# A chunked delta-rule recurrence on eight cores: two of the three terms of its output issued ahead of the solution, and its last turn in PSUM banks of its own

## The chip, the cores and the metric

The program runs on all 8 NeuronCores of one Trainium2 chip (trn2). The metric is the device time of the slowest core in microseconds (us), the median of several executions.

## The reference, cut to what matters

One step of a decoder trunk of one layer: projections with a token shift, an RWKV-7 time mixing, a pooling mixer, gates, and a feed-forward part. What this change touches is the time mixing of 12 heads of 64 columns:

```python
def step(s, inp):                       # the state s is [value, key] for each head
    r_t, w_t, k_t, v_t, kk_t, a_t = inp
    sa = einsum('bhvk,bhk->bhv', s, -kk_t)
    s = s * w_t + sa (kk_t * a_t)^T + v_t k_t^T
    return s, einsum('bhvk,bhk->bhv', s, r_t)      # the output o
...
mean = jnp.mean(o, axis=-1); var = jnp.mean(square(o - mean), axis=-1)   # of each head
o = (o - mean) * rsqrt(var + GN_EPS) * ln_x_w + ln_x_b
bonus = sum(r * k * r_k, axis=-1) * v
o_rwkv = (o + bonus) * g                # g = sigmoid(xg) @ w_gate_up
```

The prompt has 2048 tokens; each core also takes one sample of 8 tokens with a state of its own.

## The kernel before, in words

Three phases run one after the other. Phase a projects (a tensor `s_fm` of features goes to DRAM), phase b is the recurrence, phase c the branches, the output product and the feed-forward part. Every core runs phases a and b over the whole prefix of its own 256 tokens, since the state passes from token to token; only for its own tokens does it form outputs.

Phase b goes in **turns** of one tile of 128 tokens. `turns` (called at the end of each engine's block) runs `body(t, u, n)` for t from 0 to 17, with n tokens in tile t: 128 for t < 16, 8 for the sample (t = 16) and 0 for t = 17. A tile is solved in one turn and used in the next: turn t builds the triangular matrices of tile t and inverts them, and finishes tile q = t - 1 (n2 tokens): its right side `x` (`inner`), the solution `u` (`solve`), the output (`attend`), and the state (`states`, `take_state`, `carry_state`). Outputs exist for q = 14, 15, 16 alone (`outputs`), so the change concerns turns 15, 16 and 17. Each engine's order is written out by hand, and waits on semaphores (`S[...]`) tie the engines together. At the head of a turn each engine waits for the drain of every other engine in the turn before (`begin`).

The order of a turn, by engine, where the change touches it:

- **TensorE** (PE): `inner` with the transposes between, then a loop over pairs of heads (`h0` = 0, 2, ... 10) that forms the score matrices (line 1146), into PSUM tiles `pA` and `pB`; VectorE masks them (lines 920 and 921), one head after the other. `solve` (line 1332) stands ahead of the scores of pair 2, a third of `attend` (lines 1340 to 1342: state, solution `xu[:, 1]`, values) ahead of each of the pairs 4, 6 and 8. Then come the `bonus` products (line 1161, 2 columns each), the transposes of the first level (line 1179), `states` (lines 1354 and 1356), and the levels `l` of the inversion (lines 1287, 1299, 1305), with the gate's product `gate` (line 1369) after (l, g) = (0, 1) and the output's transposes `mixed` (line 1095, and 1377 for the pooling windows) later. `attend`, `states`, `gate` and `mixed` all write the same tile `pD` (two banks of 512 columns), so each waits until the one before it has been read.
- **VectorE** (DVE): masks; at head 10 `norm_mean` (lines 1040, 1043, 1046: mean, and `oc` = o - mean); after the heads `norm_var` (line 1052) and the copy of the bonus (line 946); at level 0 `take_state` (line 1026) and `norm_apply` (line 1056); later `gate_apply` (line 1061), `finish` (lines 1067, 1071) and `scale_state` (line 1016).
- **GpSimd** (POOL): pooling windows (lines 734 to 742), the products for the bonus (line 650), bonus times values plus `lnb` (lines 654, 657), then the wait for the variance, the epsilon and the power -0.5 (lines 659, 661), only then `first_level` (line 685: what TensorE transposes at line 1179) and `low_part` (line 721), then `carry_state` (line 691: decay of the state), the product by `lnw` (line 671) and the sum with the bonus (line 674), and the keys of the next tile.
- **ScalarE** (ACT): the copies out of PSUM; among them `take` (line 853: x and u), `squares` (line 858) and its `finish` (lines 865 to 868).
- **SyncE** (SP): loads the next tile's features, stores each tile's `oT` (line 619) and, at the end, the states (lines 622, 625).

The last turn (t = 17, n = 0) has nothing of a next tile to do: `take` x, solve, all of `attend`, `norm_mean`, `states`, `take_state`, `norm_var`, the power, `carry_state`, `gate`, `norm_apply`, `lnw`, the bonus, `gate_apply`, `mixed`, `finish`, one after the other, all by way of `pD`.

## Time and profile before

| what | value |
|---|---|
| median of 3 runs | 1655.48 us (1653.92 to 1655.84) |
| the profiled execution's own time | 1655.81 us |
| span of its slowest core (core 2) | 1653.9 us |
| spans of the eight cores | 1636.7 to 1653.9 us |
| busy: PE, PEld, DVE, ACT, POOL | 84%, 77%, 62%, 41%, 25% of the span |
| mean granted TensorE clock | 0.919 to 0.929 |

PE is the TensorE matmul, PEld its weight load (it overlaps PE). A timeline row has the start, the busy time of the merged instructions, the engine, the line, the operation, output<-inputs, the shapes, the number of instructions, and in square brackets the idle time of that engine ahead of it with what released it. A fp32 matmul of the program shows as two or more instructions. Granted clock 1.0 is 2.4 GHz, 0.5 is 1.2 GHz. The profiled execution took 1655.81 us, 1.9 us more than its slowest core's span.

### The profile page before, as it was taken

The page shows a single profiled execution, that of the slowest core. Times are in us where ns is not written, and L with a number is a line of the kernel's source. Part 1 is how long each engine was busy: PE and PEld are TensorE (multiplying, and loading weights), DVE is VectorE, ACT ScalarE, POOL GpSimd, SP SyncE. Part 2 cuts the span into 40 slices and gives each one's busy share as a digit, 9 for nine tenths or more (in the row PEclk, how much of TensorE's full clock was granted, in tenths as well). Part 3 has the DMA queues.
Part 4 walks back from the last instruction along what each step waited for, and adds up shares of the span by engine and source line. Part 5 has one row for each costly group of instructions (what it writes and reads, how often), then busy time and mean ns, then how long its engine had stood idle before and what let it go on. Part 6 is the DMA issues. An engine that isn't in the chain of part 4 may idle for free. (4 is left out here: it accounts for less than half of the span.)

```text
span 1653.9 us, 31975 instructions; the slowest of 8 cores (1636.7 to 1653.9 us)
## 1 busy us (share of the span) xinstructions
PE 1393.8 (84%) x13067; PEld 1268.9 (77%) x13067; DVE 1029.6 (62%) x2020; ACT 674.2 (41%) x1268; POOL 413.8 (25%) x314
## 2 busy tenths in 40 slices
PE   6989999999568888888888888887968646899996
PEld 5989999999457777667777777776757426799996
DVE  5655555794267777776777777777662316666742
ACT  4110101233155556665565566554532103544441
POOL 2100000364034332333343333333432220100001
PEclk9989999999779999998999999999976557899998
DMA  5621222264400000000000000011001119456650
GB/s 167 180 77 47 84 69 72 61 190 146 118 22 22 23 22 23 17 6 22 23 22 22 22 22 10 14 34 36 7 1 28 31 32 301 126 160 184 199 184 27
DMA packets 87920, 117.93 MB, mean 71 GB/s; under 512 B 15392, under 2 KB 71200, under 8 KB 87648
## 3 DMA queue, kind: packets, MB, share of 16 engines
q1 hardware_dynamic: 87776, 115.88, 23.6%
q8 instruction: 106, 1.74, 0.5%
q14 instruction: 38, 0.31, 0.1%
HBM read 95.09 MB, written 20.77 MB: 70 GB/s over the span
## 5 line engine op out<-in xcount | busy, mean ns | idle before, releaser
L63 PE MATMUL a_pp<-a_xh,a_wh 128*128 128x384 f32 (+2 forms) x824 | 264.4, 321 | 16.5 <-DVE a_wl L182 12.1
L64 PE MATMUL a_pp<-a_xl,a_wh 128*128 128x384 f32 (+2 forms) x824 | 262.4, 319 | 0.0
L65 PE MATMUL a_pp<-a_xh,a_wl 128*128 128x384 f32 (+2 forms) x824 | 262.4, 318 | 0.0
L955 DVE TENSOR_TENSOR b_x<-b_pB,b_lvl 128x512 f16<-128x512 f32 (+1 forms) x246 | 157.4, 673 | 66.0 <-PE b_pB L1287 64.5
L63 PEld LDWEIGHTS a_pp<-a_xh,a_wh 128*128 128x128 f32 x824 | 159.6, 194 | 17.7 <-issue 12.1
L64 PEld LDWEIGHTS a_pp<-a_xl,a_wh 128*128 128x128 f32 x824 | 159.6, 194 | 0.0
L65 PEld LDWEIGHTS a_pp<-a_xh,a_wl 128*128 128x128 f32 x824 | 159.4, 193 | 0.0
L1550 DVE TENSOR_TENSOR c_wl<-c_wraw,c_wh 128x1024 fp32r<-128x1024 f32 (+1 forms) x76 | 99.4, 1308 | 59.0 <-ACT c_wh L1507 57.0
L1287 PE MATMUL b_pB<-b_t,b_ph 128*128 128x128 f16 (+1 forms) x984 | 94.8, 223 | 44.6 <-DVE b_x L955 24.7
L1507 ACT ACTIVATE c_wh<-c_wraw 128x1024 fp32r<-128x1024 f32 (+1 forms) x76 | 85.7, 1128 | 102.1 <-PE c_pb L65 34.1
L1287 PEld LDWEIGHTS b_pB<-b_t,b_ph 128*128 128x128 f16 (+1 forms) x984 | 61.5, 99 | 72.6 <-DVE b_x L955 38.5
L786 ACT ACTIVATE b_t<-b_pA 128x512 f16<-128x512 f32 (+1 forms) x147 | 80.8, 549 | 68.7 <-PE b_pA L1299 65.3
L786 ACT ACTIVATE b_t<-b_pC 128x512 f16<-128x512 f32 (+1 forms) x147 | 85.0, 578 | 54.6 <-PE b_pC L1299 54.6
L364 DVE SCALAR_TENSOR_TENSOR a_out<-a_dif,a_mu,a_raw 128x384 f32<-128x384 f32 (+2 forms) x85 | 70.1, 824 | 34.4 <-DMA s_fm<-a_out 26.0
L63 PE MATMUL c_pa<-c_o,c_wh 128*128 128x264 f32 x224 | 67.5, 301 | 27.1 <-DMA c_o<-s_o 17.6
L716 POOL TENSOR_TENSOR b_rn<-b_rn,b_mhalf 128x12 f32<-128x12 f32 (+1 forms) x17 | 38.5, 2267 | 192.4 <-DVE b_rn L994 192.4
L182 POOL TENSOR_TENSOR a_wl<-a_wraw,a_wh 128x1024 fp32r<-128x1024 f32 x29 | 72.5, 2513 | 49.6 <-ACT a_wh L178 49.5
L249 POOL TENSOR_TENSOR a_rstd<-a_rstd,a_mhalf 128x3 f32<-128x3 f32 x6 | 6.0, 993 | 269.4 <-DVE a_rstd L321 269.4
L685 POOL TENSOR_TENSOR b_tt<-b_ph,b_w 128x512 f16<-128x512 f16 (+1 forms) x34 | 37.6, 1107 | 130.7 <-DVE b_ph L932 130.7
L1487 POOL TENSOR_TENSOR c_rstd<-c_rstd,c_mhalf 128x3 f32<-128x3 f32 x3 | 2.6, 857 | 267.9 <-DVE c_rstd L1567 267.9
L721 POOL TENSOR_TENSOR b_pl<-b_lT,b_ph 128x512 f16<-128x512 f32 (+1 forms) x51 | 67.6, 1352 | 1.3 <-DVE b_ph L932 1.3
L178 ACT ACTIVATE a_wh<-a_wraw 128x1024 fp32r<-128x1024 f32 x38 | 39.4, 1055 | 69.8 <-DMA a_wraw<-in_w_in 61.9
(266 smaller groups left out, 3881.6 us busy)
## 6 DMA issues: line engine op xcount, KB each, us to landing
c_wraw<-in_w_ffn_in SPq DMA_DIRECT2D x44, 512.0 KB, 4.0
a_wraw<-in_w_in SPq DMA_DIRECT2D x38, 512.0 KB, 5.0
b_fm<-s_fm SPq DMA_DIRECT2D x14, 832.0 KB, 5.3
c_wraw<-in_w_ffn_out SPq DMA_DIRECT2D x16, 704.0 KB, 4.8
s_fm<-a_out SPq DMA_DIRECT2D x52, 192.0 KB, 2.0
a_xraw<-in_xT SPq DMA_DIRECT2D x16, 384.0 KB, 8.1
s_fm<-a_out SPq DMA_DIRECT2D x33, 128.0 KB, 1.8
c_wraw<-in_w_branch SPq DMA_DIRECT2D x8, 512.0 KB, 10.4
```

The source lines that it names most:

```text
L63: pe.matmul(out, lhs[0], rhs[0], start=first, stop=False)
L64: pe.matmul(out, lhs[0], rhs[1], start=False, stop=False)
L65: return pe.matmul(out, lhs[1], rhs[0], start=False, stop=last)
L178: act.activation(slot(i)[0], wraw[:, i % NWRAW], ACT.Copy).then_inc(wh_done, 1)
L182: eng.tensor_tensor(slot(i)[1], wraw[:, i % NWRAW], slot(i)[0].bitcast(F32), ALU.subtract).then_inc(sem, 1)
L364: dve.scalar_tensor_tensor(out[:, b, 0:w], dif[:, 0:w], mu[:, s:s + 1], raw[:, b, 1:1 + w], ALU.mult, ALU.add).then_inc(mixed_done, 1)
L721: pool.tensor_tensor(pl[0:n, hs, 0:n], lT[0:n, hs, 0:n], ph[0:n, hs, 0:n], ALU.subtract).then_inc(S["plt"], 1)
L786: act.activation(dst, src, ACT.Copy).then_inc(S["tc"], 1)
L955: dve.tensor_tensor(x16[0:n, hs, 0:n], bank(pB, g % 2, n), lb, ALU.mult).then_inc(S["xm"], 1)
L1287: mm = pe.matmul(o[0:n, 0:n], ph[0:n, k, 0:n], t16[0:n, k, 0:n], start=True, stop=True)
L1507: act.activation(wh[:, i % NSPLIT, 0:width(i)], wraw[:, i % NRAW, 0:width(i)], ACT.Copy).then_inc(wh_done, 1)
L1550: dve.tensor_tensor(wl[:, i % NSPLIT, 0:width(i)], wraw[:, i % NRAW, 0:width(i)], wh[:, i % NSPLIT, 0:width(i)].bitcast(F32), ALU.subtract ...
```

## The change

- **TensorE, turns 15 and 16.** `attend` is cut in two. `attend_known` has the state's term and the values' term; it goes to `pC` ahead of the pairs 4 and 6 (6 heads each), without waiting for the solution. Ahead of pair 4 stand a wait for `bets`, and the `bonus` products with their wait for `rkp` (they came after the last scores before; they now write columns 384 on of `pC`). The solution's term of all 12 heads comes ahead of pair 8, `states` ahead of pair 10. `states` no longer waits for `oc`; the third transposes of the first level, which go to `pC`, now do. `gate` waits for `dsa` (the state's change taken by VectorE) where it waited for `sn` (the state decayed by GpSimd). At `mixed` the pooling windows' product comes ahead of the transposes.
- **VectorE, turns 15 and 16.** `norm_mean` reads `pC`; `take_state` moves from level 0 to between `norm_var` and the copy of the bonus.
- **GpSimd, turns 15 and 16.** `first_level` of g = 0 stands behind the products of the bonus, that of g = 1 behind the sum with `lnb`, both ahead of the wait for the variance. Turn 14 and earlier keep their order.
- **End of turn 16.** TensorE runs `inner` and `attend_known` (into `pA`) of the sample's 12 heads there, behind the residual products and ahead of the last products of the inversion; ScalarE takes x there.
- **Turn 17.** TensorE: `solve`, 3 filler matmuls of 512 columns (`keep_clock`), the solution's term into `pA`, 3 fillers, `gate` into `pB`, `states` into `pD`, 8 fillers into `pC`, the windows' product, then `mixed`, into `pC`. GpSimd multiplies `oc` by `lnw` beside the variance (`ow`); VectorE scales that product, adds the bonus itself and applies the gate, and takes the state after that.

```diff
@@ gpsimd body
+                if n:
+                    first_level(t, 0, n)
                 if outputs:
                     pool.wait_ge(S["u"], done(q))
...
                     pool.tensor_tensor(xu[0:n2, 0], xu[0:n2, 0], lnb[0:n2], ALU.add).then_inc(S["lb"], 1)
+                if n:
+                    first_level(t, 1, n)
+                if outputs:
+                    if not n:
+                        pool.wait_ge(S["oc"], done(fx(q)))
+                        pool.tensor_tensor(weighted[0:n2], oc[0:n2], lnw[0:n2], ALU.mult).then_inc(S["ow"], 1)
                     pool.wait_ge(S["var"], done(fx(q)))
...
                 if n:
-                    for g in range(2):
-                        first_level(t, g, n)
                     for g in range(3):
                         low_part(t, g, n)
                 if q >= 0:
                     carry_state(q, u2, n2)
-                if outputs:
+                if outputs and n:
                     pool.wait_ge(S["onr"], done(fx(q)))
@@ vector body
-                if two and not n:
-                    take_state(q, u2, n2)
                 if outputs:
                     norm_var(q, n2)
+                if outputs and n:
+                    take_state(q, u2, n2)
                 if n:
                     if full(t):
                         dve.wait_ge(S["bonus"], done(fx(t)))
-                        dve.tensor_copy(bon[0:n, u], pC[0:n, 0, 0:H]).then_inc(S["bonc"], 1)
+                        dve.tensor_copy(bon[0:n, u], pC[0:n, 0, 384:384 + H]).then_inc(S["bonc"], 1)
...
                 else:
-                    norm_apply(q, n2)
-                    gate_apply(q, n2)
-                    finish(q, n2)
+                    dve.wait_ge(S["rs"], done(fx(q)))
+                    dve.wait_ge(S["ow"], done(0))
+                    dve.tensor_tensor(heads(on, n2), heads(weighted, n2), mv[0:n2, 3, :, None].broadcast_to([n2, H, HD]), ALU.mult).then_inc(S["onr"], 1)
+                    dve.wait_ge(S["onr"], done(fx(q)))
+                    dve.wait_ge(S["lb"], done(fx(q)))
+                    dve.tensor_tensor(on[0:n2], on[0:n2], xu[0:n2, 0], ALU.add).then_inc(S["onb"], 1)
+                    gate_apply(q, n2, pB)
+                    take_state(q, u2, n2)
+                    finish(q, n2, pC)
@@ tensor body
                         if two and h0 == (2 if full(t) else 4):
                             solve(q, u2, n2)
-                        if outputs and 4 <= h0 < 10:
+                        if outputs and h0 in (4, 6):
+                            pe.wait_ge(S["bets"], done(t))
+                            if h0 == 4:
+                                bonus(t, n)
+                            attend_known(pC, u2, range(3 * h0 - 12, 3 * h0 - 6), n2)
+                        if outputs and h0 == 8:
                             pe.wait_ge(S["us"], done(q))
-                            attend(u2, range(2 * h0 - 8, 2 * h0 - 4), n2)
+                            attend(pC, u2, n2)
+                        if outputs and h0 == 10:
+                            states(q, u2, n2)
...
                 else:
                     solve(q, u2, n2)
+                    keep_clock(pB, 3)
                     pe.wait_ge(S["us"], done(q))
-                    attend(u2, range(H), n2)
-                if two and not n:
+                    attend(pA, u2, n2)
+                    keep_clock(pB, 3)
+                    gate(q, u2, n2, pB)
                     states(q, u2, n2)
+                    keep_clock(pC, 8)
+                    mixed_windows(q, u2, n2, pC)
...
+                    else:
+                        pe.wait_ge(S["s0c"], done(t))
+                        pe.wait_ge(S["ol"], done(fx(q)))
+                        pe.wait_ge(S["pll"], done(fx(q)))
+                        inner(u, range(H), n)
+                        attend_known(pA, u, range(H), n)
...
+            def attend_known(p, u2, hs, n):
 
                 for h in hs:
                     if h % 2 == 0:
+                        pe.matmul(blk(p, h // 2, P, P, n), ar[:, u2, h // 2, 1, 0:n], sc[:, h // 2], start=h % 6 == 0, stop=False)
+                    pe.matmul(pdh(p, h, n), m3[0:n, u2, h, 2, 0:n], vt[0:n, u2, hc(h)], start=False, stop=False)
+
+            def attend(p, u2, n):
+
+                for h in range(H):
+                    mm = pe.matmul(pdh(p, h, n), m3[0:n, u2, h, 0, 0:n], xu[0:n, 1, hc(h)], start=False, stop=h % 6 == 5)
+                mm.then_inc(S["o"], 1)
...
             def states(q, u2, n):
 
                 pe.wait_ge(S["us"], done(q))
-                if full(q):
-                    pe.wait_ge(S["oc"], done(fx(q)))
...
                 if (l, g) == (0, 1):
-                    gate(q, u2, n2)
+                    pe.wait_ge(S["dsa"], done(q))
+                    gate(q, u2, n2, pD)
...
-            def gate(q, u2, n2):
-                pe.wait_ge(S["sn"], done(q))
+            def gate(q, u2, n2, p):
```

## Rows read from the trace of the kernel before

**Rows 1.** Spans and mean granted clock of two of the eight cores.

```profile
core 2: 1653.9 us, clock 0.919
core 5: 1651.3 us, clock 0.923
```

**Rows 2.** Timeline of core 2, PE, turn 15 (start, busy, line, ...).

```profile
1190.62 0.49 PE L1340 MATMUL b_pD<-b_sc,b_ar 128*128 128x128 f32 x2
...
1192.99 0.70 PE L1146 MATMUL b_pA<-b_ar,b_be 64*128 64x256 f32 x4
...
1201.80 1.50 PE L1161 MATMUL b_pC<-b_rk,b_sq 128*128 128x2 f32 x12
1212.38 0.58 PE L1179 MATMUL b_pB<-b_ident,b_tt 128*128 128x128 f16 x4 [9.08 <-POOL b_tt L685]
1213.41 0.61 PE L1179 MATMUL b_pB<-b_ident,b_tt 128*128 128x128 f16 x4 [0.45 <-POOL b_tt L685]
...
1214.37 0.48 PE L1354 MATMUL b_pD<-b_xu,b_bet 128*64 128x64 f32 x4
...
1217.13 0.91 PE L1287 MATMUL b_pB<-b_t,b_ph 128*128 128x128 f16 x8
...
1223.31 1.70 PE L1369 MATMUL b_pD<-b_wgate,b_sg 128*128 128x384 f32 x4 [3.00 <-POOL b_st L691]
```

**Rows 3.** Timeline of core 2, PE, turn 16.

```profile
1272.41 0.79 PE L1340 MATMUL b_pD<-b_sc,b_ar 128*128 128x128 f32 x2 [0.71 <-ACT b_xu L853]
...
1286.51 0.45 PE L1161 MATMUL b_pC<-b_rk,b_sq 128*8 128x2 f32 x12
...
1294.07 0.35 PE L1179 MATMUL b_pB<-b_ident,b_tt 8*8 8x8 f16 x8 [7.11 <-POOL b_tt L685]
...
1301.35 2.92 PE L1369 MATMUL b_pD<-b_wgate,b_sg 128*128 128x384 f32 x4 [2.68 <-POOL b_st L691]
```

**Rows 4.** Timeline of core 2, all engines, turn 17.

```profile
1335.85 1.01 DVE L1040 TENSOR_REDUCE b_mv<-b_pD 8x6 f32<-8x384 f32 x2 [21.05 <-PE b_pD L1342]
...
1338.13 0.84 ACT L858 ACTIVATE b_on<-b_oc 8x768 f32<-8x768 f32 x1 [11.28 <-DVE b_oc L1046]
...
1342.26 0.94 DVE L1052 TENSOR_REDUCE b_mv<-b_on 8x12 f32<-8x768 f32 x1
...
1347.52 1.79 POOL L671 TENSOR_TENSOR b_on<-b_on,b_lnw 8x768 f32<-8x768 f32 x1 [0.89 <-DVE b_on L1056]
...
1352.21 0.80 PE L1095 MATMUL b_pD<-b_ident,b_on 8*128 8x8 f32 x6 [2.80 <-DVE b_on L1061]
```

**Rows 5.** Timeline of core 2, POOL, turn 15.

```profile
1189.71 1.81 POOL L650 TENSOR_TENSOR b_sq<-b_fm,b_km 128x768 f32<-128x768 f32 x1
```

**Rows 6.** Timeline of core 2, DVE, turn 15.

```profile
1204.69 0.29 DVE L920 COPY_PREDICATED b_lT<-b_mask,b_pB 128x128 f32<-128x128 uint32 x1
...
1208.38 0.16 DVE L946 COPY b_bon<-b_pC 128x12 f32<-128x12 f32 x1
...
1220.46 1.11 DVE L1026 TENSOR_TENSOR b_st<-b_sc,b_pD 64x384 f32<-64x384 f32 x2
```

**Rows 7.** Timeline of core 2, PE, the fillers that close turn 16.

```profile
1314.52 1.46 PE L1090 MATMUL b_pB<-b_zeros,b_ident 128*128 128x512 f16 x3
```

**Rows 8.** The instructions on tile b_on: times ns min/median/max, first and last start.

```profile
L1056 DVE TENSOR_TENSOR b_on<-b_oc,b_mv x3: 958/959/1586, 1221.6 to 1345.9; 128x768 f32<-128x768 f32 x2, 8x768 f32<-8x768 f32 x1
```

**Rows 9.** Windows of core 2, PE: length, busy (instructions), clock, DMA share, GB/s.

```profile
1202.00:1204.00 2.00, 1.30 (x12) 1.00 0.00 0
1204.00:1206.00 2.00, 0.00 (x0) 0.53 0.00 0
...
1217.00:1272.00 55.00, 44.47 (x413) 0.78 0.09 22
```

**Rows 10.** The same columns, core 2's row above and core 5's below.

```profile
1272.00:1282.00 10.00, 9.59 (x57) 0.52 0.00 0
...
1272.00:1282.00 10.00, 7.68 (x101) 0.96 0.01 2
```

More of the change, by code:

```diff
@@ L559, in phase_b @@
         full = lambda t: t >= NPRE
+        out_bank = lambda q: pC if q < NT else pA
+        weighted = ke[:].rearrange("p b t -> p (b t)")
         fx = lambda t: t - NPRE
@@ L959, in body @@
                             dve.tensor_copy(dst, src).then_inc(S["ttd"], 1)
-                        if l == 0 and two:
+                        if l == 0 and two and not outputs:
                             take_state(q, u2, n2)
@@ L1107, in body @@
                 outputs = two and full(q)
-                if two:
+                if two and n:
                     pe.wait_ge(S["s0c"], done(q))
-                    if n:
-                        pe.wait_ge(S["kn"], done(t))
+                    pe.wait_ge(S["kn"], done(t))
                     inner(u2, range(0, 6), n2)
@@ L1120, in body @@
                     turn6(lambda b: blk(pB, b, P, P, n), lambda b: ke[:, b, 0:n], n, "ket", True)
-                if two:
+                if two and n:
                     inner(u2, range(6, H), n2)
@@ L1157, in body @@
                     pe.wait_ge(S["bets"], done(t))
-                    if full(t):
-                        pe.wait_ge(S["rkp"], done(fx(t)))
-                        for b in range(RB):
-                            mm = pe.matmul(pC[0:n, 0, 2 * b:2 * b + 2], sq[:, b, 0:n], rk[:, b], start=True, stop=True)
-                        mm.then_inc(S["bonus"], 1)
+                    if full(t) and not outputs:
+                        bonus(t, n)
                 else:
                     solve(q, u2, n2)
+                    keep_clock(pB, 3)
                     pe.wait_ge(S["us"], done(q))
-                    attend(u2, range(H), n2)
-                if two and not n:
+                    attend(pA, u2, n2)
+                    keep_clock(pB, 3)
+                    gate(q, u2, n2, pB)
                     states(q, u2, n2)
+                    keep_clock(pC, 8)
+                    mixed_windows(q, u2, n2, pC)
                 if n:
@@ L1175, in body @@
                             pe.wait_ge(S["t2u"], done(t))
+                            if outputs:
+                                pe.wait_ge(S["oc"], done(fx(q)))
                         else:
@@ L1180, in body @@
                         mm.then_inc(S["t2"], 1)
-                        if two and g == (2 if full(t) else 1):
+                        if two and not outputs and g == (2 if full(t) else 1):
                             states(q, u2, n2)
@@ L1232, in body, with bonus @@
                 else:
-                    gate(q, u2, n2)
-                    mixed(q, u2, n2)
+                    mixed(q, u2, n2, pC)
                 pe.drain().then_inc(turn["pe"], 1)
+            def bonus(t, n):
+                pe.wait_ge(S["rkp"], done(fx(t)))
+                for b in range(RB):
+                    mm = pe.matmul(pC[0:n, 0, 384 + 2 * b:386 + 2 * b], sq[:, b, 0:n], rk[:, b], start=True, stop=True)
+                mm.then_inc(S["bonus"], 1)
             def head_sums(t):
@@ L1360, in meanwhile, with mixed, mixed_windows @@
                 if (l, g) == (0, 1):
[L1361 removed]
+                    pe.wait_ge(S["dsa"], done(q))
+                    gate(q, u2, n2, pD)
                 if (l, g) == ((3, 1) if n == P else (1, 2)):
[L1363 to L1366 removed]
+                    pe.wait_ge(S["og"], done(fx(q)))
+                    mixed_windows(q, u2, n2, pD)
+                    mixed(q, u2, n2, pD)
+            def gate(q, u2, n2, p):
                 pe.wait_ge(S["sgm"], done(fx(q)))
                 for c in range(2):
[L1369 removed]
+                    mm = pe.matmul(p[0:n2, c, 0:384], sg[:, u2, 0:n2], wgate[:, 384 * c:384 * c + 384], start=True, stop=True)
                 mm.then_inc(S["g"], 1)
[L1372 removed]
+            def mixed(q, u2, n2, p):
                 pe.wait_ge(S["og"], done(fx(q)))
[L1374 removed]
+                turn6(lambda b: blk(p, b, n2), lambda b: on[0:n2, b * P:b * P + P], n2, "ot", False)
+            def mixed_windows(q, u2, n2, p):
                 pe.wait_ge(S["fd"], done(2 * fx(q) + 1))
                 for b in range(2):
[L1377 removed]
+                    mm = pe.matmul(p[:, b, 384:384 + n2], pmap[:, b], pc[:, b, 0:n2], start=True, stop=True)
                 mm.then_inc(S["pmm"], 1)
```

46 lines of the change are left out of this document (17 added, 29 removed), and 2 rows, old and new, of the table S.

## The prediction

> **What bounds the kernel now.** First the cores: the time is that of the slowest, core 2, with core 5 2.6 us behind it [rows 1]. Then the timelines of core 2 over turns 15 to 17. Up to the last scores of turn 15 TensorE is nearly without a gap; the bonus starts at 1201.80. Then it stands idle for 9.08 us, released by GpSimd's first level, which stands behind the variance in GpSimd's order. Three microseconds more go at the gate's product, released by GpSimd's decay of the state [rows 2]. Turn 16 repeats this with 7.11 and 2.68 us of idle [rows 3]. In turn 17 nothing of a next tile covers anything: from the first read of the output at 1335.85 to the transposes of the result at 1352.21 go 16.4 us, one small operation after another [rows 4]. So a chain bounds these turns, and not an engine's sum; what is saved there comes off the span, as phase c waits for the last stores.
>
> **Turn 15.** *Ahead of the last scores.* The output's products are the same matmuls in another order: nothing. The bonus (1.50 us by its row, some 1.4 until the next can start) and `states` (1214.37 to 1217.13, 2.8 us) now stand ahead of the last scores [rows 2]. The bonus also waits for GpSimd's products, which end at 1189.71 + 1.81 = 1191.52 [rows 5], where TensorE arrives at 1190.62 [rows 2]: a new stall of 0.9 us, with everything that TensorE has left in the turn queued behind it. The waits for `bets` and the solution are met. The last scores end near 1201.8 + 1.4 + 2.8 + 0.9 = 1206.9.
> *VectorE's tail.* From its first mask of the last pair to the bonus copy it took 3.7 us; `take_state`, 1.1 us, comes in between [rows 6]. `norm_mean` runs while TensorE is in `states`. So the copy, for which the transposes of the first level still wait, starts at about 1207.2 + 3.7 + 1.1 = 1212.0, and the transposes at 1212.1 in place of 1212.38: 0.3 us. GpSimd's two pieces are long done by then; what is late next is the bonus copy.
> *Behind it.* From the first transposes to the first product went 4.75 us; `states` leaves that stretch (2.8), and so does the wait for the second piece (0.45): 3.2 us. The gate's stall of 3.0 goes, as `dsa` is long done, but this stretch now runs at the half clock that the idle time leaves: the gate's product took 1.70 us mostly at the full clock and 2.92 at half [rows 2, 3], and the products beside it slow likewise. I leave 1.5 us of the 3.0. Sum: 0.3 + 3.2 + 1.5 = 5.0 us.
>
> **Turn 16**, the same without the stall, as GpSimd is early there. The 0.71 us of waiting for the solution is covered, and the bonus (0.45) moves into it: 0.3. Last scores: 1286.5 - 0.3 + 2.8 = 1289.0. Masks and sums of 8 columns (0.9, an estimate), the variance (0.94 [rows 4]) and `take_state` (1.1 [rows 6]) bring the transposes to about 1292.2 in place of 1294.07: 1.9. `states` behind them goes: 2.8. The gate's stall: 2.7. Sum 7.4. The next to be late is GpSimd's product and sum for the result, 1.8 each; for that I take 0.4 back: 7.0.
>
> **Turn 17.** The sample's work that moves into turn 16 is on the path either way. ScalarE's copy of x is covered, about 0.8 us with its handing over, but the copy of u, as long, is replaced by 3 fillers at the half clock, 1.46 [rows 7]: together 0.2. Behind the output: the squares ended at 1338.13 + 0.84 = 1338.97, but the variance started at 1342.26, behind `states` and `take_state`: 3.3 [rows 4]. The scaling took 1.59 us beside GpSimd's decay of the state and 0.96 in the turns before [rows 8]: 0.6, if nothing of GpSimd runs beside it. The product by `lnw` (1.79 and 0.1 of handing over) goes beside the variance: 1.9. The sum with the bonus, on VectorE, takes 0.95 by that scaling's form, in place of as much as the product by `lnw` [rows 4]: 0.9. Together 0.2 + 3.3 + 0.6 + 1.9 + 0.9 = 6.9. The windows' product no longer lies behind the transposes (0.7); against that, the 14 fillers, near 0.5 each by rows 7, and the gate are queued ahead of `mixed`, and at the half clock TensorE may get to it 1.4 us late. I take 7.4 in all, between 6 and 9.5.
>
> Of VectorE beside GpSimd the profile shows 1.59 against 0.96 us for one form [rows 8]. The Trainium skill (SBUF — State Buffer, "Who interferes with whom") says that a VectorE instruction with two SBUF inputs contends with a GpSimd instruction that reads SBUF, one blocking the other. That speaks against a first level put beside VectorE's sums: by it turn 15 would lose up to one such collision, 0.6 us. VectorE has slack there, so I take nothing.
>
> **The clock.** Core 2's clock was full at 1202 to 1204 and at half over most of 1204 to 1206; ahead of the fall lay the bonus, of 2 columns each, and under 1 us of idle [rows 9]. The change puts 0.9 us of stall and the same bonus into the middle of turn 15: 2.3 us with next to nothing in the array. From below this costs nothing. From above, the clock stays at half to the end of the scores. The output's terms took 3 x 2.37 = 7.1 us (1190.62 to 1192.99, a third) of the 11.2 us to the bonus, and about 13.5 of the 14.1 us at the half clock in turn 16 [rows 2, 3]: 6.4 us, and with the scores slowed likewise 9. Since dense scores stand between, I take 4.2, near the middle. In turn 16 core 2 lost its clock where it waited for the solution, and core 5 did not: 0.52 against 0.96 over 1272 to 1282 [rows 10]. With that wait filled core 2 should keep it and come off by some 6 us; then it is no longer the slowest, and only the 2.6 us to core 5 count [rows 1].
> The Trainium skill (TensorE: Matmul & The Clock Gate, "Why this matters for your kernels") warns of idle gaps between bursts of matmuls, longer ones than this stall. By that alone the clock would hold, with the time of the first rival below.
>
> **Sum.** 5.0 - 4.2 + 7.0 + 2.6 + 7.4 = 17.8 us. From the profiled execution's 1655.81 that is 1638.0; the median of the runs is 0.3 lower, which I leave out.
>
> **Rivals.**
> - *The clock of turn 15 holds.* 4.2 us more: 1633.8. For it: the stall itself is short. Against: the fall at 1204 [rows 9]. Chance 0.22.
> - *The worse clock.* The fall in turn 15 costs the whole 9 us, and the slowest core loses its clock in turn 16 again (no 2.6): 5.0 - 9.0 + 7.0 + 7.4 = 10.4, so 1645.4. Chance 0.2.
> - *The slower side: the clock does not come back.* From the stall at 1191 TensorE stays at half to 1272. Price: 9 us up to the scores; of 1217 to 1272, 44.5 of 55 us busy at a mean clock of 0.78 [rows 9], some 25 us of matmuls ran at the full clock, which would take up to 21 more, 16 with what VectorE hides. 25 against 5.0 + 7.0 + 7.4 = 19.4: 1661. It decides from the point where neither scores nor products bring the clock back. Against it: the gate's 1.70 us at 1223 shows the clock back after 9 us of idle [rows 2]. Chance 0.03.
> - *No gain.* If the bonus copy held the transposes as long as the variance did, or the end of turn 17 waited for TensorE's fillers and phase c for its loads, the time would stay near 1654. Chance 0.04.
> - The forecast has 0.51. That the change doesn't do what it says is excluded: `first_level` needs only VectorE's `ph`, there before the variance.
>
> **Numbers.** 0.2%, 3.3 us, is about what a measurement of this kernel can tell from no change. Faster 0.93, within 0.2% 0.04, slower 0.03, from these cases. The range takes in the first two rivals and the bounds of turn 17: 1630 to 1648.
>
> **What would show it.** TensorE idle for about 0.9 us in turn 15, released by GpSimd's line of products for the bonus; idle of 4 to 5 us ahead of the first-level transposes in turn 15 and of 3 in turn 16, released by VectorE; none at the gate; a stretch at half clock between 1193 and 1207; 9 to 10 us in place of 16.4 in turn 17. The forecast is wrong if gate or result wait for GpSimd as before, or if the clock's rows differ from this.

## The result, and the profile after

The changed kernel took 1631.95 us (median of 4 executions, 1631.37 to 1635.78), beside 1654.70 of the kernel before; ratio 0.9877, 95% interval 0.9843 to 0.9912. In a second series it took 1636.22 beside 1655.12, ratio 0.9907 (0.9871 to 0.9943). So 22.8 and 18.9 us came off, where the prediction had 17.8.

The time is that of the slowest of eight cores, and which core that is depends on where each of them begins turn 15: their solutions of turn 15 start up to 17 us apart, from 1171.8 to 1189.0 us in the first profile after. Two other numbers are steadier, and the experiments below are read by them: the **mean span of the eight cores** (kernel before: 1641.2, 1641.5 and 1641.4 us in three series; changed kernel: 1623.0 and 1623.6), and the time of a **turn** on each core, here from the start of one solution to the start of the next, and from turn 17's solution to the last store of the output. Medians are over all executions, while ratios and means leave out those in which one die shows a lowered clock; the second series' mean of the changed kernel also leaves out one more, of 1647.61 us, with 0.904 to 0.913 on cores 0 to 3 where the others have 0.925 or more (with it 1625.6).

First the spans and clocks of three cores of the profile after, which took 1631.37 us:

```profile
core 1: 1629.5 us, clock 0.927
...
core 4: 1629.3 us, clock 0.931
...
core 7: 1629.5 us, clock 0.932
```

All three end within 0.2 us of each other, though core 4 began turn 15 5.8 us behind core 1.

The times of the turns in us, from the timelines of all eight cores of each profile:

| | turn 15 | turn 16 | turn 17 to the store | sum, median core |
|---|---|---|---|---|
| before | 79.5 to 83.3, median 81.8 | 48.3 (core 2: 54.6) | 31.4 (cores 2, 3 and 6: 32.1) | 161.6 |
| after, first profile | 73.3 to 84.4, median 81.8 | 47.5 | 18.5 | 147.7 |
| after, second series | 73.1 to 84.4, median 78.3 | 47.5 | 18.5 | 144.3 |

Turns 16 and 17 together fell from 79.8 us (80.5 on cores 3 and 6) to 66.0, and on core 2, which had lost its clock in turn 16 before the change, from 86.8 to 66.0. Turn 15 is another matter: it did not move on the median core of the first profile. The timeline of TensorE on core 1 in turn 15 says why (start, busy, engine, line, operation, and in brackets the idle time ahead of it and what ended it; it answers to [rows 2]):

```profile
1183.19 2.89 PE L1367 MATMUL b_pD<-b_xu,b_tt 128*128 128x64 f32 x24
...
1188.12 1.47 PE L1269 MATMUL b_pC<-b_rk,b_sq 128*128 128x2 f32 x12 [0.97 <-POOL b_sq L652]
...
1200.47 5.38 PE L1380 MATMUL b_pC<-b_xu,b_m 128*128 128x64 f32 x24
...
1217.22 1.01 PE L1203 MATMUL b_pB<-b_ident,b_tt 128*128 128x128 f16 x8 [5.29 <-DVE b_bon L955]
...
1221.93 1.51 PE L1406 MATMUL b_pD<-b_wgate,b_sg 128*128 128x384 f32 x4
```

The stall of 0.97 us stands ahead of the bonus, released by GpSimd, as forecast. The gate has no idle ahead of it. The idle time ahead of the transposes is 5.29 us here (6.35 on a core that kept its clock, below), where the forecast had 4 to 5. But the terms of `us` took 5.38 us at L1380. The windows of the same core (length, busy time and count of PE, PEld, DVE, ACT and POOL, granted clock, DMA share, GB/s) show the clock:

```profile
1183.00:1190.00 7.00, 6.03 (x53) 5.36 (x50) 3.62 (x13) 0.89 (x2) 5.13 (x9) 1.00 0.11 7
1191.00:1200.00 9.00, 9.00 (x41) 7.58 (x41) 1.47 (x6) 0.00 (x0) 2.84 (x2) 0.50 0.01 2
1200.00:1211.00 11.00, 11.00 (x86) 9.48 (x84) 5.09 (x17) 0.00 (x0) 1.16 (x1) 0.50 0.00 0
```

TensorE is without a gap from 1191 to 1211 and still runs at 1.2 GHz. Core 0 of the changed kernel's second series kept 2.4 GHz there, with the same stall and the same bonus:

```profile
1183.72 2.89 PE L1367 MATMUL b_pD<-b_xu,b_tt 128*128 128x64 f32 x24
...
1188.64 1.47 PE L1269 MATMUL b_pC<-b_rk,b_sq 128*128 128x2 f32 x12 [0.97 <-POOL b_sq L652]
...
1196.39 2.89 PE L1380 MATMUL b_pC<-b_xu,b_m 128*128 128x64 f32 x24
...
1209.31 1.01 PE L1203 MATMUL b_pB<-b_ident,b_tt 128*128 128x128 f16 x8 [6.35 <-DVE b_bon L955]
...
1213.84 1.51 PE L1406 MATMUL b_pD<-b_wgate,b_sg 128*128 128x384 f32 x4
```

The same 24 matmuls took 2.89 us, and the gate's product came 30.1 us behind the start of the solution, where core 1 above had 38.7. By core of that second profile: no half clock in mid-turn on cores 0 and 4 (turn 15 takes 73.1 and 73.4 us), 3.4 us of it on core 2 (74.9), 6.8 on cores 1, 5 and 6 (78.5, 78.3, 78.2), 20.5 on cores 7 and 3 (81.3 and 84.4). In the first profile seven of eight cores lost it, six of them for 20.5 us.

Turn 16 on core 1, TensorE again ([rows 3] before):

```profile
1282.23 0.34 PE L1203 MATMUL b_pB<-b_ident,b_tt 8*8 8x8 f16 x8 [4.34 <-DVE b_bon L955]
...
1284.12 2.93 PE L1406 MATMUL b_pD<-b_wgate,b_sg 128*128 128x384 f32 x4
...
1290.43 1.22 PE L1416 MATMUL b_pD<-b_pc,b_pmap 128*128 128x128 f32 x4 [1.78 <-DVE b_on L1076]
...
1297.34 0.16 PE L1347 MATMUL b_pB<-b_t,b_ph 8*8 8x8 f16 x1 [3.93 <-DVE b_x L983]
```

No core lost its clock ahead of the last scores of turn 16. The idle time ahead of the transposes is 4.34 us, where the forecast had 3. The gate starts 19.1 us behind the solution's start at 1265.02; on the cores before that kept their clock it was 26.4. And turn 17, from the first read of the output to the transposes of the result ([rows 4] before), all engines:

```profile
1319.34 1.01 DVE L1055 TENSOR_REDUCE b_mv<-b_pA 8x6 f32<-8x384 f32 x2 [8.21 <-PE b_pA L1380]
...
1322.50 0.94 DVE L1067 TENSOR_REDUCE b_mv<-b_on 8x12 f32<-8x768 f32 x1 [0.91 <-ACT b_on L867]
...
1326.10 0.95 DVE L996 TENSOR_TENSOR b_on<-b_ke,b_mv 8x768 f32<-8x768 f32 x1 [2.66 <-POOL b_mv L671]
1327.09 0.95 DVE L999 TENSOR_TENSOR b_on<-b_on,b_xu 8x768 f32<-8x768 f32 x1
...
1329.07 0.53 PE L1110 MATMUL b_pC<-b_ident,b_on 8*128 8x8 f32 x6 [1.80 <-DVE b_on L1076]
```

That is 9.7 us in place of 16.4. VectorE has no GpSimd instruction beside its scaling, which takes 0.95 us and not 1.59.

### The profile page after: what moved, and what is told of

Its sections match the earlier page's. It is cut to its first block and busy times, and to the rows that moved or that the text cites. A ratio compares the mean times of both kernels' runs of the same rounds, so it can differ in the third digit from the quotient of the medians.

```text
span 1629.5 us, 32007 instructions; the slowest of 8 cores (1617.1 to 1629.5 us)
## 1 busy us (share of the span) xinstructions
PE 1392.5 (85%) x13081; PEld 1263.8 (78%) x13081; DVE 1026.3 (63%) x2021; ACT 673.8 (41%) x1268; POOL 410.0 (25%) x313
## 5 line engine op out<-in xcount | busy, mean ns | idle before, releaser
L964 DVE TENSOR_TENSOR b_x<-b_pB,b_lvl 128x512 f16<-128x512 f32 (+1 forms) x246 | 157.7, 673 | 49.3 <-PE b_pB L1322 47.6
L1322 PEld LDWEIGHTS b_pB<-b_t,b_ph 128*128 128x128 f16 (+1 forms) x984 | 61.2, 99 | 73.1 <-DVE b_x L964 38.8
L862 ACT ACTIVATE b_xu<-b_pD 128x768 f32<-128x768 f32 (+1 forms) x34 | 27.6, 811 | 98.2 <-PE b_pD L1367 70.3
```

The lines of the kernel that those rows point to most:

```text
L964: dve.tensor_tensor(x16[0:n, hs, 0:n], bank(pB, g % 2, n), lb, ALU.mult).then_inc(S["xm"], 1)
L1322: mm = pe.matmul(o[0:n, 0:n], ph[0:n, k, 0:n], t16[0:n, k, 0:n], start=True, stop=True)
```

## The experiments

Each kernel is the changed one with the edit shown, or stands on the kernel with the late bonus where that is said.

**1. The changed kernel again**, as the base of its series.

> The changed kernel itself, beside the others of this series on one chip, as their base. Its turns 15 to 17, from the start of turn 15's solution to the store of turn 17, took 147.8 us on the median core in its first profile (161.6 before the change); the run with GpSimd's bonus products first took 139.9, yet its ratio to the kernel before was 0.9869 where the changed kernel's was 0.9877. If the execution's slowest core is what hides the 8 us, the same shows here: 147 to 148 us for the turns, ratio 0.987 to 0.990, and a mean over the cores 5 to 8 us above that of the run with the products first (1620.7). If the 8 us are real on the slowest core too, the time is 1634 to 1638.

Measured: 1636.22 us, ratio 0.9907; the mean over the cores 1623.6 (standard error 1.1); turns 15 to 17 in 144.3 us on the median core. Neither branch of the expectation came as a whole: the turns took less than 147 us, the mean lies 2.9 us above that of experiment 2 and not 5 to 8, the ratio is just above 0.990, and the time lies in the 1634 to 1638 of the second branch. The fall of the clock differs from core to core and from execution to execution. A profile of one execution tells what a fall costs, not how often it comes.

**2. GpSimd's bonus products ahead of its window sums.**

```diff
-                if outputs:
-                    mix_windows(q, u2, n2)
                 if n and full(t):
                     pool.wait_ge(S["km"], done(t))
                     pool.tensor_tensor(sq[:, :, 0:n], ...).then_inc(S["rkp"], 1)
+                if outputs:
+                    mix_windows(q, u2, n2)
```

> GpSimd's products for the bonus stand ahead of its window sums, so TensorE finds them ready; the bonus stays in the middle of the scores. Theory A1 (the wait is needed for the fall): no idle ahead of the bonus, the clock holds in turn 15, which takes some 62 us; time 1624 to 1630. Theory A2 (the bonus alone is enough, 1.5 us of 2 columns each): the clock falls as before in most cores, turn 15 takes 69 to 72 us, only the wait of 1 us is gone, and the time is 1630 to 1632. Rival B as in the run with the late bonus: as A2.

Measured: 1630.55 us, ratio 0.9869 (0.9844 to 0.9894), mean over the cores 1620.7 (0.9). The wait is gone, and the bonus is where it was. On core 1:

```profile
1182.81 1.50 PE L1269 MATMUL b_pC<-b_rk,b_sq 128*128 128x2 f32 x12
```

```profile
1186.00:1192.00 6.00, 6.00 (x51) 5.12 (x50) 2.78 (x12) 0.00 (x0) 3.60 (x3) 1.00 0.01 3
1192.00:1199.00 7.00, 5.15 (x78) 4.19 (x76) 5.11 (x18) 0.66 (x1) 1.16 (x1) 1.00 0.00 0
```

The clock is full behind the bonus, on all eight cores, up to the end of the scores. Turn 15 took 71.6 to 74.5 us. Expectation A1 held for the clock and A2 fell: the bonus alone does not lower the clock. The time, expected at 1624 to 1630, came just above. By the means 2.3 to 2.9 us were won on the changed kernel, by the turns of the profiles, of one execution each, 4.4 to 7.2.

**3. Five fillers ahead of that wait.**

```diff
                             if h0 == 4:
+                                keep_clock(pC, 5)
                                 bonus(t, n)
```

> Five fillers (512 columns each, some 0.22 us at the full clock) stand ahead of the wait for the bonus products in turns 15 and 16, and fill the wait of 1 us in turn 15; nothing else is changed. Theory A1 (idle time that the chip sees): clock full, turn 15 at 62 us in every core, time 1624 to 1630, though turn 16 pays up to 1 us for fillers that cover nothing. Theory A2 (the bonus alone is enough): clock falls, 70 us, time 1632 to 1633. Rival B: as A2.

Measured: 1630.71 us, ratio 0.9875 (0.9849 to 0.9901), mean 1622.7 (0.8). The fillers took 1.25 us on core 1, and no wait is left behind them:

```profile
1178.75 1.25 PE L1105 MATMUL b_pC<-b_zeros,b_ident 128*128 128x512 f16 x5
1179.84 1.40 PE L1270 MATMUL b_pC<-b_rk,b_sq 128*128 128x2 f32 x12
```

The clock was full on all cores up to the end of the scores. Turn 15 took 73.2 to 75.5 us, turn 16 0.9 more than without the fillers (48.4). So matmuls on zeros in place of the idle time are enough to hold the clock. Faster the kernel is not by more than can be told: the mean is 0.3 to 0.9 us below the changed kernel's, and the time lies just above the 1624 to 1630 expected.

**4. The bonus behind the last scores**, ordered behind VectorE's reads of the output in the same bank. (The same edit without this wait was tried first and gave no time.)

```diff
                             pe.wait_ge(S["bets"], done(t))
-                            if h0 == 4:
-                                bonus(t, n)
...
-                    if full(t) and not outputs:
+                    if full(t):
+                        if outputs:
+                            pe.wait_ge(S["oc"], done(fx(q)))
                         bonus(t, n)
```

> The bonus goes back behind the last scores in turns 15 and 16, and waits there for VectorE's reads of the output, which lie in the same bank; all else is the changed kernel. Theory A (the clock of turn 15 falls where 1 us of waiting for GpSimd's bonus products meets the bonus of 2 columns each, both in mid-stream): neither is there, the clock stays full from the solution to the last scores, and the bonus at the end is covered by VectorE's masks. From the start of turn 15's solution to the store of turn 17: 138 to 140 us on the median core in place of 147.8, and the clock falls only behind the last scores. Rival B (the clock falls by the new order of the output's products): 147 us and the half clock from 1190 on.

Measured: 1624.79 us, ratio to before 0.9828 (0.9800 to 0.9856) against 0.9907 of the changed kernel beside it, mean 1616.3 (0.8) against 1623.6: 7.2 us. In the profiled execution cores 0 to 3 have a mean clock of 0.905 to 0.913 and cores 4 to 7 of 0.934 to 0.936; on the latter turns 15 to 17 took 135.5 to 138.5 us. On core 6 the stretch from the solution to the last scores:

```profile
1183.00:1200.00 17.00, 16.98 (x174) 14.60 (x172) 9.73 (x35) 0.81 (x1) 10.06 (x12) 1.00 0.09 6
```

```profile
1201.24 1.47 PE L1269 MATMUL b_pC<-b_rk,b_sq 128*128 128x2 f32 x12 [1.26 <-issue]
1206.18 1.01 PE L1203 MATMUL b_pB<-b_ident,b_tt 128*128 128x128 f16 x8 [3.46 <-issue]
```

17 us without idle at the full clock, and the transposes 23.1 us behind the solution's start at 1183.1, against 25.6 of a core of the changed kernel that kept its clock: the wait and the bonus were on the path themselves, 2.5 us. Theory A held, and rival B (the order of the output's products) fell.

**5. The wait without the bonus.** On experiment 4, TensorE still waits in mid-stream:

```diff
                             pe.wait_ge(S["bets"], done(t))
+                            if h0 == 4:
+                                pe.wait_ge(S["rkp"], done(fx(t)))
                             attend_known(...)
```

> The kernel with the late bonus, in which TensorE still waits for GpSimd's bonus products in mid-stream, where the bonus had stood. Of the pair 'wait and bonus' only the wait is there (the run with GpSimd's products first had the bonus without the wait, and kept its clock up to the last scores). Theory P (only the two together empty TensorE for long enough): idle of 1 us ahead of the output's known terms, the clock full until the last scores on all cores, turns 15 to 17 in 139 to 140 us on the median core. Theory S (the wait alone does it, the bonus adds nothing): the clock falls at the output's terms on most cores, for 3 to 20 us, and the turns take 142 to 148 us.

Measured: 1626.33 us, ratio 0.9835 (0.9814 to 0.9857), mean 1617.0. The wait is there, and the clock stays full on all eight cores to the last scores. Core 1:

```profile
1186.64 0.46 PE L1376 MATMUL b_pC<-b_sc,b_ar 128*128 128x128 f32 x2 [0.97 <-POOL b_sq L652]
```

```profile
1188.00:1195.00 7.00, 7.00 (x60) 6.11 (x59) 3.29 (x13) 0.00 (x0) 4.38 (x3) 1.00 0.18 12
```

Turns 15 to 17: 137.3 us on the median core. Theory P held. Neither the wait nor the bonus takes the clock, only the one right behind the other.

**6. The first level of GpSimd behind the variance again.**

```diff
-                if n:
-                    first_level(t, 0, n)
...
-                if n:
-                    first_level(t, 1, n)
...
                 if n:
+                    for g in range(2):
+                        first_level(t, g, n)
                     for g in range(3):
                         low_part(t, g, n)
```

> GpSimd's two pieces of the first level stand behind the variance again (add and power, 2.5 us), in turns 15 and 16; all else is the changed kernel. If that order carries what the prediction says, the first piece is ready 2.3 us and the second 3.4 us after the point at which the transposes now start (they start 0.4 us behind the bonus copy, and the power ends 1.6 us behind it, each piece 1.16 us): 3 to 3.5 us in turn 15 and as much in turn 16, with TensorE released there by GpSimd: time 1637 to 1639. If VectorE's tail hides most of it: under 2 us in all, 1631.5 to 1633.5.

Measured: 1641.42 us (12 executions; 1637 to 1639 expected), ratio 0.9945 (0.9921 to 0.9968), mean 1630.9 (1.0): 7.3 to 7.9 us above the two means of the changed kernel. Core 5 kept its clock, and shows the price in turn 15:

```profile
1204.62 0.58 PE L1201 MATMUL b_pB<-b_ident,b_tt 128*128 128x128 f16 x4 [8.78 <-POOL b_tt L691]
...
1209.93 1.51 PE L1404 MATMUL b_pD<-b_wgate,b_sg 128*128 128x384 f32 x4
```

The gate's product comes 33.3 us behind the solution's start at 1176.6, in place of 30.1, and the turn took 76.3 us in place of 73.2: 3.1. In turn 16 the sample's tile is 8x8 and GpSimd's pieces are short, so it took 47.6 us on the median core in place of 47.5, and not the 3 more that I expected. The mean says more than 3 us; the seven other cores of its profile lost their clock in turn 15, for 3.4 to 20.5 us. Whether this order makes that fall likelier stays open.

**7. The state's products and its taking behind the first level again**, the gate waiting as in the changed kernel.

```diff
-                        if outputs and h0 == 10:
-                            states(q, u2, n2)
...
-                        if two and not outputs and g == (2 if full(t) else 1):
+                        if two and g == (2 if full(t) else 1):
                             states(q, u2, n2)
...
-                if outputs and n:
-                    take_state(q, u2, n2)
...
-                        if l == 0 and two and not outputs:
+                        if l == 0 and two:
                             take_state(q, u2, n2)
```

> TensorE's products for the state go back behind the transposes of the first level, and with them VectorE's taking of the state behind level 0; the gate waits for that, as in the changed kernel. The first level on GpSimd stays early, the output's terms too. By the prediction the products cost 2.8 us ahead of the last scores and save as much behind the transposes, the gain being the gate's stall (1.5 and 2.7 us) and the sums of the output, 2.2 us on VectorE, that run beside them: 2 to 5 us more in each of turns 15 and 16 here, with idle ahead of the gate's product again. Rival (the early first level alone carries both turns): within 1 us of the changed kernel in each turn.

Measured: 1638.32 us, ratio 0.9911 (0.9889 to 0.9934), mean 1628.2 (0.8), 4.6 above the changed kernel's mean in the same series. On core 0, with its clock kept through turn 15's scores:

```profile
1202.54 1.01 PE L1199 MATMUL b_pB<-b_ident,b_tt 128*128 128x128 f16 x8 [6.92 <-DVE b_bon L953]
...
1211.06 1.56 PE L1402 MATMUL b_pD<-b_wgate,b_sg 128*128 128x384 f32 x4 [1.31 <-DVE b_st L1039]
...
1275.72 2.93 PE L1402 MATMUL b_pD<-b_wgate,b_sg 128*128 128x384 f32 x4 [1.00 <-DVE b_st L1039]
```

The transposes come earlier (24.4 us behind the solution's start at 1178.1, in place of 25.6), the gate later (32.9 in place of 30.1), with idle ahead of it. Turn 15 cost 2.9 us more (76.0 against 73.1) and turn 16 2.6 (50.1 against 47.5). The expectation of 2 to 5 for each held at its lower half. On four cores turn 17 took 19.9 us in place of 18.5 as well.

**8. Turn 17 as before**, and turn 16 without the sample's work at its end. Output in the bank of the old kernel, x and the known terms in turn 17, the state taken ahead of the variance, GpSimd's product and sum, no fillers (VectorE's part of the diff):

```diff
                     norm_mean(q, n2)
+                    take_state(q, u2, n2)
...
-                    dve.tensor_tensor(heads(on, n2), heads(weighted, n2), ...)
...
-                    dve.tensor_tensor(on[0:n2], on[0:n2], xu[0:n2, 0], ALU.add)
-                    gate_apply(q, n2, pB)
-                    take_state(q, u2, n2)
-                    finish(q, n2, pC)
+                    norm_apply(q, n2)
+                    gate_apply(q, n2, pD)
+                    finish(q, n2, pD)
```

> Turn 17 alone as before: its output in the old banks, x taken and the known terms computed there, the state taken ahead of the variance, GpSimd's product by lnw and sum with the bonus, no fillers. Turns 15 and 16 as changed. By the prediction's sum this gives back 7.4 us (6 to 9.5): from the start of turn 16's solution to the store of turn 17 some 73 us in place of 65.9, the output to the transposes of the result 16 us in place of 9.7. Rival (the gain of the last two turns lies in turn 16, and turn 17's savings are covered): 66 to 68 us.

Measured: 1642.20 us, ratio 0.9935 (0.9910 to 0.9960), mean 1632.8 (1.1). From turn 16's solution to the last store 74.1 us on every core (42.1 and 32.0), against 66.0: 8.1, and by the means 9.2 (1.6). VectorE and TensorE on core 0:

```profile
1318.01 1.01 DVE L1046 TENSOR_REDUCE b_mv<-b_pD 8x6 f32<-8x384 f32 x2 [21.05 <-PE b_pD L1366]
...
1334.29 0.81 PE L1101 MATMUL b_pD<-b_ident,b_on 8*128 8x8 f32 x6 [7.20 <-DVE b_on L1067]
```

16.3 us from the output to the transposes, as before the change.

**9. The gate behind GpSimd's decay of the state**, on experiment 4:

```diff
-                    pe.wait_ge(S["dsa"], done(q))
+                    pe.wait_ge(S["sn"], done(q))
                     gate(q, u2, n2, pD)
```

> The kernel with the late bonus, with the gate's product waiting for GpSimd's decay of the state again (as before the change) in place of VectorE's taking of it. If the gate's stall of 3.0 and 2.7 us went by this wait, it comes back: 4 to 5.5 us over turns 15 and 16. If it went because the state's products and its taking stand ahead (GpSimd's decay then ends 0.6 to 0.9 us behind the point at which the gate starts), it costs 0.5 to 1.5 us in both turns together.

Measured: 1625.74 us, ratio 0.9830 (0.9808 to 0.9852), mean 1617.4; turns 15 to 17 in 137.2 us on the median core, as much as with experiment 5. The stalls are 0.36 and 0.82 us (core 1), and they move nothing behind them:

```profile
1209.55 1.56 PE L1406 MATMUL b_pD<-b_wgate,b_sg 128*128 128x384 f32 x4 [0.36 <-POOL b_st L699]
...
1272.03 2.93 PE L1406 MATMUL b_pD<-b_wgate,b_sg 128*128 128x384 f32 x4 [0.82 <-POOL b_st L699]
```

The second expectation held and even its 0.5 us were too much: the gate's stall of before went because the state is ready earlier (experiment 7 brings a stall back with the new wait), and not because the gate waits for another engine.

**10. No fillers at the end of turn 16 and in turn 17**, on experiment 4:

```diff
-                    keep_clock(pB, 3)
                     pe.wait_ge(S["us"], done(q))
                     attend(pA, u2, n2)
-                    keep_clock(pB, 3)
                     gate(q, u2, n2, pB)
                     states(q, u2, n2)
-                    keep_clock(pC, 8)
...
-                    keep_clock(pB, 3)
+                    if t < NT:
+                        keep_clock(pB, 3)
```

> The kernel with the late bonus, without the 14 fillers of turn 17 and the 3 at the end of turn 16. If they only cost: the solution of turn 17 starts 1.2 us earlier and the last products 0.3 us, together 1.5 us less from turn 16's solution to the last store (64.1 in place of 65.6); the clock is at half there with and without them. If they buy clock for the gate and the state's products, those take longer, but what ends turn 17 is VectorE's and GpSimd's chain: no more than 0.5 us is lost of the 1.5.

Measured: 1625.01 us, ratio 0.9830 (0.9805 to 0.9854), mean 1616.3. Turn 16 took 45.9 us in place of 47.1, and from turn 17's solution to the store 18.3 in place of 18.5: 1.4 us less, in place of 1.5 expected. In the times, whose intervals are 4 us wide, this cannot be seen.

**11. Turn 16's tail in another order**, on experiment 10:

```diff
-                        if l == (3 if n == P else 1):
+                        if l == (3 if n == P else 0):
                             scale_state(t, u)
...
                         if g == 2:
+                            if t == NT:
+                                pe.wait_ge(S["s0c"], done(t))
+                                attend_known(pA, u, range(H), n)
                             pe.wait_ge(S["rr"], done(3 * t))
                         residual(t, g, n)
...
                         inner(u, range(H), n)
-                        attend_known(pA, u, range(H), n)
```

> The kernel without fillers, and turn 16's tail in another order: the sample's known terms of the output go ahead of the last residual into the 4 us in which TensorE waits for VectorE there, and VectorE scales the state for the sample ahead of the gate's product and the result, where it has 1.7 us of slack. The known terms take 6.3 us at the half clock, of which 4 lie in the gap: turn 16 takes some 4 us less than without this, from turn 16's solution to the last store 60 in place of 64; time about 5 to 6 us below the kernel with the late bonus, some 1617 to 1620. Rival (the known terms delay the residual, and what VectorE makes of it, by as much): under 1 us of gain.

Measured: 1622.66 us (lowest 1616.63), ratio 0.9810 (0.9781 to 0.9838), mean 1612.1 (1.0). Turn 16 took 42.2 us in place of 45.9; from its solution to the store 60.5 on every core. The mean is 4.2 us below experiment 10's and 10.9 to 11.5 below the changed kernel's: this version beats both kernels. The median lies above my 1617 to 1620; why is not shown. The 3.7 us of turn 16 are those of two edits together, and how they divide was not tested.

## Why the prediction held, point by point

- **Result.** 17.8 us were forecast, 22.8 and 18.9 measured at the slowest core, 17.9 to 18.4 by the means. 1631.95 lies in the range, but 6 us below the number, and nearer to the 1633.8 of the first rival, whose condition (the clock of turn 15 holds) one core of eight met in that profile. So the time does not tell the forecast from this rival; the rows and experiments 2 to 5 do. The terms were off both ways: turn 15's own gain and turn 17 brought more than forecast, turn 16 brought less, and the fall of the clock cost more on average. That they nearly cancel in the sum is in part luck.
- **Turn 15's own gain** (the term of 5.0) was 8.7 us where the clock held: 81.8 to 73.1. By the gate 6.5 us were won (36.6 to 30.1 behind the solution's start), and the forecast had 5.0: I had left half of the gate's 3.0 us of stall to the half clock, and all of it went. The stretch from the transposes to the first product gave 3.5 (forecast 3.2). Another 2.2 us came behind the gate, which I had at nothing. Six of the eight cores before fell to half clock there again, for 3.4 us or more; cores 0 and 7 did not, and their turn 15 took 79.5 us. TensorE alone, behind the gate, on core 0 and then on core 1 of the kernel before:

```profile
1218.00:1238.00 20.00, 14.45 (x215) 1.00 0.20 54
```

```profile
1222.00:1224.00 2.00, 2.00 (x15) 0.50 0.00 0
```

  From the gate to the next solution core 0 before took 42.9 us, and core 0 after 43.0. So the 2.2 us are this second fall, which no core after had that kept its clock in mid-turn. That the gate's stall of 3.0 us set it off was not tested.
- **The transposes of turn 15** came at 25.6 us behind the solution's start, where they had come at 25.7 and the forecast had them 0.3 sooner. That step was near the mark because two of its terms missed and cancelled. Core 0 of the second series, TensorE and VectorE:

```profile
1200.27 0.34 PE L1389 MATMUL b_pD<-b_xu,b_bet 128*64 128x64 f32 x4
...
1201.82 0.70 PE L1167 MATMUL b_pB<-b_ar,b_be 64*128 64x256 f32 x4
1201.87 1.00 DVE L1055 TENSOR_REDUCE b_mv<-b_pC 128x6 f32<-128x384 f32 x2
...
1204.06 0.30 DVE L929 COPY_PREDICATED b_lT<-b_mask,b_pB 128x128 f32<-128x128 uint32 x1
```

  The state's products took 1.6 us (1200.27 to 1201.82), not the 2.8 that I had taken from a row at the half clock, so the last scores ended 4.1 us later than before and not 5.1. But `norm_mean`, which I had put beside these products, began only at their end, and VectorE reached the last pair's masks 1.1 us behind the scores (1202.96 to 1204.06) in place of 0.3. Its 6.35 us of idle ahead of the transposes, in place of 4 to 5, tell the same.
- **The clock in turn 15** (the term of 4.2, between 0 and 9). Sign, place and cause were as argued, and experiments 2 to 5 show the cause: wait and bonus one behind the other. The size is not one number: 0 to 11 us by core, which is beyond the 9 that I had as the most. Why some cores keep their clock behind the same pair stays open. The mean of turn 15 was 80.6 and 77.8 us in the two profiles, against 73.2 with the clock kept: 7.4 and 4.6 on average. Experiment 4, which takes away this fall and the 2.5 us of the wait and the bonus, brought 7.2 us by the means.
- **The skill's rule.** On the cores of the changed kernel a wait of 0.97 us stood ahead of a loss of up to 20.5 us of full clock. The Trainium skill (TensorE: Matmul & The Clock Gate, "Why this matters for your kernels") warns of idle gaps between bursts, longer ones than this. By it alone the first rival would have come; the profile had it on two cores of eight in the second series and on one in the first, so the measurement decides against it here. Experiment 5, the same wait ahead of dense products, agrees with the rule.
- **Turn 16** (7.0). Experiment 8, which has turn 16 without the sample's work at its end, gives it by itself: 6.3 us (48.34 to 42.06). The transposes came 1.9 us sooner as forecast, and the gate 7.3 (26.4 to 19.1), where the steps up to there had 7.4. Behind it 1.0 was lost again, and not the 0.4 I gave back: the result's chain is late next, by its scaling on VectorE (1.60 us beside GpSimd's decay, in place of 0.96) and then GpSimd's product and sum. On core 1 after:

```profile
1283.99 0.83 POOL L699 TENSOR_TENSOR b_st<-b_st,b_ep 128x384 f32<-128x384 f32 x1
1284.04 1.60 DVE L1071 TENSOR_TENSOR b_on<-b_oc,b_mv 128x768 f32<-128x768 f32 x1
...
1289.42 0.95 DVE L1076 TENSOR_TENSOR b_on<-b_on,b_pD 128x768 f32<-128x768 f32 x1 [0.96 <-POOL b_on L682]
```

  VectorE's multiplication by the gate (L1076) starts 5.3 us behind the gate's start at 1284.12, and 4.4 before the change. The gate is no longer what turn 16 waits for: experiment 9 delays it by 0.9 us there, and the turn takes the same 47.1. The 3.93 us of idle at L1347, behind VectorE's finish and the scaling of the state, are no cost of the change: the kernel before has 3.97 there. Experiment 11 goes around them.
- **The early first level** carries turn 15 (3.1 us, experiment 6) and nothing in turn 16. My steps had put no separate price on it in either.
- **Turn 17** (7.4, 6 to 9.5). 8.1 us by experiment 8, or 7.5 against the five cores before whose clock came back to full for 3.4 us in turn 17 (31.4 us for it; 32.1 on the other three, 32.0 in experiment 8, where it came back on none). From output to transposes 6.7 us were won (16.4 to 9.7), the sum of the steps had 6.9 (the first of them, 0.2, ahead of the output). The fillers that I priced at up to 1.4 us there cost 0.2 at most; those that close turn 16 cost 1.3 (experiment 10), and bought nothing in either place.
- **Core 2's clock** (2.6). It kept its clock in turn 16, which went from 54.6 to 47.5 us, and it was no longer the slowest. By the means over the cores 17.9 to 18.4 us were won, at the slowest core 18.9 to 22.8: 1.0 to 4.4 us are left for this term. As the slowest core is another in each execution, its size is not shown more closely than that.
- **Collisions of VectorE and GpSimd.** I took nothing for the first level beside VectorE's sums, and experiment 6 gives a gain from having it there. In turn 16 I had left the collision out too, and there it cost 0.6 us (the rows at turn 16).

## What to carry to other kernels

Work that is moved into a dense stretch of TensorE brings its waits with it: look for the pair of a short wait and thin matmuls, and take one of the two away (another place, an earlier product, fillers), for here 1 us of waiting cost up to 11 us of turn. When the last engine of a chain has slack, move the work that makes the next engine wait, and not the wait: experiments 7 and 9 differ by 2.6 to 2.9 us a turn against nothing. A step that comes out right can hold two wrong terms; the idle times ahead of it show them. On eight cores compare mean spans and stage times by core; the slowest core's time mixes the stages with where it happened to start.

## What the hardware showed that I had not expected

- TensorE ran 20 us without a gap at 1.2 GHz, right behind 0.97 us of idle and 1.47 us of 2-column matmuls; the same pair left the clock at 2.4 GHz on other cores of the same execution. With either of the two alone it fell on none of 8 cores. Over all profiles: with the pair in mid-turn (both of the changed kernel, experiments 6, 7 and 8) it fell on 34 of 40 cores ahead of the last scores, without the pair (experiments 2 to 5 and 9 to 11) on none of 56.
- Five matmuls on zeros in place of the idle time held the clock as well as real work did (experiment 3).
- In experiment 11 VectorE's scaling of the state ran beside GpSimd's product for the result. Here are the rows of core 1:

```profile
1272.06 1.75 DVE L1071 TENSOR_TENSOR b_on<-b_oc,b_mv 128x768 f32<-128x768 f32 x1
1273.73 2.62 DVE L1031 TENSOR_TENSOR b_sc<-b_st,b_em 64x384 f32<-64x384 f32 x2
1273.89 2.05 POOL L679 TENSOR_TENSOR b_on<-b_on,b_lnw 128x768 f32<-128x768 f32 x1 [0.90 <-DVE b_on L1071]
```

Its two halves took 2.62 us, where they take 0.55 each elsewhere. The Trainium skill (SBUF — State Buffer, "Who interferes with whom") says that one of two such instructions is locked out while the other runs, and the trace agrees: 1.5 us more, as long as most of GpSimd's own product. TensorE waited 1.17 us for VectorE behind it, and the version is still the fastest.
